# A hybrid encoder step on one core: order and forms of TensorE's work in the recurrent pair chain

### What is the reference?

```python
def _rwkv7_group(p, shift_prev, s0, mu, w0, w2, a0, a2, g2, k_k, k_a, r_k, lnx_g, lnx_b):
    prev = jnp.concatenate([shift_prev, pf[:, :-1]], axis=1)
    pm = pf + (prev - pf) * mu
    r, k, v = pm[..., :W], pm[..., W:2 * W], pm[..., 2 * W:o1]
    w = -jax.nn.softplus(-(w0 + jnp.tanh(wl) @ w2)) - 0.5
    decay = jnp.exp(-jnp.exp(w))
    a = jax.nn.sigmoid(a0 + al @ a2)
    g = jax.nn.sigmoid(gl) @ g2
    kk = heads(k * k_k)
    kk = kk / jnp.maximum(jnp.sqrt(jnp.sum(kk * kk, -1, keepdims=True)), 1e-12)
    k = k * (1.0 + (a - 1.0) * k_a)
    y, s_fin = _wkv_scan(rh, dh, kh, vh, kk, kk * ah, s0)
    ... # group norm of y, bonus sum(r * k * r_k) * v
    return (yn + bonus) * g, p[:, -1:], s_fin

def layer(h, ...):
    m = concat(rwkv7_group(h @ w_in), diff_attn(h @ w_in)) @ w_out
    h = _layer_norm(ALPHA * h + m, ln1_g, ln1_b)
    f = _peer(h)     # per token and head: top 16 of 128 x 128 keys,
                     # sum of gate * gelu(u_tab[idx] . h) * v_tab[idx], rows of 1024
    h = _layer_norm(ALPHA * h + f, ln2_g, ln2_b)
```

### What was edited?

Seven things, all in the main chain of a pair:

- In the levels the identity is added to JX instead of the old X to the product: `identity` puts a bfloat16 identity (128 weights, 64 columns broadcast over the chunks) into z's bank, z = I + JX, and the new block is X z. `keep_block` is gone. Two float32 products of 256 columns a level become one of bfloat16.
- The turning of kt, bt and v into token-major form, 24 small products ahead of the levels, goes into levels 1 to 3, 8 each.
- The next pair's three raw projections (24 products of 128x128 by 256 columns), one row after `mean`, the others after `variance`, are taken a product at a time: 12 beside the four chunks' three steps, 3 after `mean`, 9 after `variance`.
- The key norm's sum and its square root come before attention's projection (`qkv`) in TensorE's order, the bonus sum after it and before the grams.
- The order of the low-rank products, and the banks of most results, change.
- VectorE makes the first join block alone and starts the levels from it; the mask of the third gram and the other four joins come behind.
- ScalarE runs a one-column Sigmoid ahead of the pair's entry.

```diff
+        ident_h = sb("ident_h", [P, P], BF16)
+        eye_h = sb("eye_h", [P, CH], BF16)
...
-        RAW = ((1, 0), (2, 2), (0, 1))
+        RAW = ((1, 0, 0), (2, 0, SEG), (0, 1, 0))
...
+                        act.activation(warm[:, :], zeros[:, 0:1], ACT.Sigmoid)
...
                         yield "raw"
+                        tl.next(S["n2_full"])
+                        act.activation(a_t[:, 0:w], pm[:, 0, 0:w], ACT.Sigmoid, bias=par[:, A0 + j:A0 + j + 1]).then_inc(S["lo_sig"], 1)
+                        act.activation(nrm[:, 0:w], pm[:, 0, SEG:SEG + w], ACT.Sqrt).then_inc(S["nrm_ready"], 1)
                         yield "shifted"
...
-                        tl.next(S["n2_full"])
-                        act.activation(nrm[:, 0:w], pm[:, 0, 0:w], ACT.Sqrt).then_inc(S["nrm_ready"], 1)
...
+                            if l < 4:
+                                act.activation(tok[:, l - 1, 0:s.chunks, :], pm[:, 0, SEG:SEG + s.width].rearrange("p (c n) -> p c n", n=CH),
+                                               ACT.Copy).then_inc(S["tok_read"], 1)
...
-            def keep_block(bank, w, old):
-
-                pe.matmul(pm[:, bank, 0:w], ident[:, :], old.rearrange("p c n -> p (c n)")[:, 0:w], start=True, stop=False,
-                          skip_group_check=True)
+            def identity(s):
+
+                pe.matmul(pm[:, 1, 0:s.width].rearrange("p (c n) -> p c n", n=CH), ident_h[:, :],
+                          eye_h[:, None, :].to_broadcast([P, s.chunks, CH]), start=True, stop=False, skip_group_check=True)
...
-            def raw_row(s, j, x, bank):
+            def raw_rows(s, j):
 
                 k = set_number("rwkv", s, j)
                 pe.wait_ge(S[f"w{k % 2}"], weights_in(k))
-                dense(pm[:, bank, 0:s.width], lambda n: column(k, x)[:, n, :], lambda n: hT[:, n, 0:s.width]).then_inc(S["raw_full"], 1)
+                for x, bank, at in RAW:
+                    for n in range(KT):
+                        m = pe.matmul(pm[:, bank, at:at + s.width], column(k, x)[:, n, :], hT[:, n, 0:s.width], start=(n == 0), stop=(n == KT - 1),
+                                      skip_group_check=True)
+                        if n == KT - 1 and x != 1:
+                            m.then_inc(S["raw_full"], 2 if x == 2 else 1)
+                        yield
+
+            def take(rows, n):
+
+                for _ in range(n):
+                    next(rows, None)
...
-                                raw_row(s, j, x, bank)
+                            take(raw_rows(s, j), 3 * KT + 1)
                         enter(pe, "pe", kind, s, j)
                         c = slice(j * P, (j + 1) * P)
-                        for bank, m, x in ((0, lora_wa[0:64, c], wl_al[0:64, 0:w]), (2, lora_wa[64:128, c], wl_al[64:128, 0:w]),
-                                           (1, lora_g[:, c], gate_in[:, 0:w])):
-                            tl.next(S["raw_read"])
-                            pe.matmul(pm[:, bank, 0:w], m, x, start=True, stop=True).then_inc(S["lo_full"], 1)
+                        pe.matmul(pm[:, 2, 0:w], lora_wa[0:64, c], wl_al[0:64, 0:w], start=True, stop=True, skip_group_check=True)
+                        pe.matmul(pm[:, 2, SEG:SEG + w], lora_g[:, c], gate_in[:, 0:w], start=True, stop=True,
+                                  skip_group_check=True).then_inc(S["lo_full"], 1)
+                        tl.next(S["raw_read"], 2)
+                        pe.matmul(pm[:, 0, 0:w], lora_wa[64:128, c], wl_al[64:128, 0:w], start=True, stop=True, skip_group_check=True)
+                        tl.next(S["sq_ready"])
+                        pe.matmul(pm[:, 0, SEG:SEG + w], ones2[:, :], sq[:, 0:w], start=True, stop=True, skip_group_check=True).then_inc(S["n2_full"], 1)
+                        tl.next(S["raw_read"])
                         yield "raw"
-                        tl.next(S["sq_ready"])
+                        yield "shifted"
+                        tl.next(S["nrm_ready"])
                         tl.next(S["lo_sig"], 3)
-                        pe.matmul(pm[:, 0, 0:w], ones2[:, :], sq[:, 0:w], start=True, stop=True).then_inc(S["n2_full"], 1)
-                        yield "shifted"
+                        tl.next(S["rkk_ready"])
+                        pe.matmul(pm[:, 0, SEG:SEG + w], ones2[:, :], rkk[:, 0:w], start=True, stop=True, skip_group_check=True)
                         yield "decay"
...
                         tl.next(S["kr_ready"])
-                        tl.next(S["nrm_ready"])
                         for c in range(s.chunks):
                             x = per_head(1, c * P, P, bt[:, cols(s, c)], kr[:, c].rearrange("p a t -> p (a t)"))
                         x.then_inc(S["g_full"], 1)
                         for c in range(s.chunks):
+                            x = per_head(0, c * CH, CH, kr[:, c, 0, :], bt[:, cols(s, c)])
+                        x.then_inc(S["g_full"], 1)
+                        for c in range(s.chunks):
                             x = per_head(2, c * P, P, kt[:, cols(s, c)], kr[:, c].rearrange("p a t -> p (a t)"))
                         x.then_inc(S["g_full"], 1)
-                        for c in range(s.chunks):
-                            per_head(0, c * CH, CH, kr[:, c, 0, :], bt[:, cols(s, c)])
-                        pe.matmul(pm[:, 0, SEG:SEG + w], ones2[:, :], rkk[:, 0:w], start=True, stop=True).then_inc(S["g_full"], 1)
                         yield "grams"
-                        tl.next(S["g_read"])
-                        for n, src in enumerate((kt, bt)):
-                            for c in range(s.chunks):
-                                for h in halves():
-                                    x = pe.matmul(pm[h, 1, n * SEG + c * CH:n * SEG + (c + 1) * CH], src[h, cols(s, c)], ident[h, h],
-                                                  start=True, stop=True, skip_group_check=True)
-                        x.then_inc(S["tok_full"], 1)
-                        tl.next(S["g_read"])
-                        for c in range(s.chunks):
-                            for h in halves():
-                                x = pe.matmul(pm[h, 2, cols(s, c)], rkv[h, 2, cols(s, c)], ident[h, h],
-                                              start=True, stop=True, skip_group_check=True)
-                        x.then_inc(S["tok_full"], 1)
-                        tl.next(S["join_ready"])
-                        tl.next(S["tok_read"], 2)
                     elif kind == "levels":
                         for l in range(1, 6):
-                            w = s.width
-                            tl.next(S["x_first" if l == 1 else "x_ready"])
+                            if l == 1:
+                                tl.next(S["g_read"])
+                                identity(s)
+                                tl.next(S["x_first"])
+                            else:
+                                tl.next(S["x_ready"])
+                            if l == 2:
+                                tl.next(S["join_ready"])
                             for c in range(s.chunks):
-                                x = per_head(1, c * CH, CH, joins[:, l - 1, c, :], xm[:, c, :])
+                                x = per_head(1, c * CH, CH, joins[:, l - 1, c, :], xm[:, c, :], False, True)
                             x.then_inc(S["z_full"], 1)
-                            if l < 5:
-                                keep_block(2, w, xm)
-                            tl.next(S["xt_ready" if l > 1 else "bon_read"])
-                            keep_block(0, w, xt)
+                            if l == 1:
+                                tl.next(S["g_read"])
+                            if l == 1:
+                                tl.next(S["bon_read"])
+                            tl.next(S["xt_ready" if l > 1 else "xt_first"])
                             tl.next(S["z_read"])
                             if l < 5:
                                 for c in range(s.chunks):
-                                    x = per_head(2, c * CH, CH, xt[:, c, :], zs[:, c, :], False, True)
+                                    x = per_head(2, c * CH, CH, xt[:, c, :], zs[:, c, :])
                                 x.then_inc(S["xm_full"], 1)
+                                identity(s)
+                            if 2 <= l <= 4:
+                                tl.next(S["tok_read"])
                             for c in range(s.chunks):
-                                x = per_head(0, c * CH, CH, zs[:, c, :], xt[:, c, :], False, True)
+                                x = per_head(0, c * CH, CH, zs[:, c, :], xt[:, c, :])
+                            if l < 4:
+                                turned = (kt, bt, rkv[:, 2])[l - 1]
+                                for c in range(s.chunks):
+                                    for h in halves():
```

(89 more changed lines are left out.)

12 lines of the change are left out of this document (5 added, 7 removed).

### What did one profiled run look like?

How to read it: one execution, slowest core, us unless ns; L and a number is a source line. 1 busy time by engine, 2 the same in 40 slices (tenths; PEclk the granted TensorE clock), 3 DMA queues, 4 the chain that set the end, 5 groups by cost and what they waited for, 6 DMA issues and landing times.

```text
span 4256.7 us, 48972 instructions
## 1 busy us (share of the span) xinstructions
PE 2900.6 (68%) x18591; PEld 1603.7 (38%) x18591; DVE 2419.8 (57%) x5633; ACT 671.5 (16%) x1913; POOL 2403.5 (56%) x2194
## 2 busy tenths in 40 slices
PE   7886476876846777778567777767646665575566
PEld 5666354445513343355124443444112322230011
DVE  3327876664874554657945556559645455573411
ACT  3321122220111122101022222201001111000000
POOL 0001366664465656665666665664766776666765
PEclk9988677987978787878788886778867566777788
DMA  3125688888788878899898897898999999999998
GB/s 109 68 80 216 218 308 308 294 326 322 292 321 339 334 272 319 329 362 368 311 373 326 328 346 272 306 380 296 369 399 349 349 368 362 385 354 348 375 366 308
DMA packets 371523, 1325.36 MB, mean 311 GB/s; under 512 B 40188, under 2 KB 75416, under 8 KB 360152
## 3 DMA queue, kind: packets, MB, share of 16 engines
q0 software_dynamic: 314576, 1145.45, 71.5%
q1 hardware_dynamic: 56712, 176.79, 11.1%
HBM read 1310.53 MB, written 11.29 MB: 311 GB/s over the span
## 4 chain that ended last, share of the span: by engine, by line
PE 20%; issue 18%; POOL 10%; DVE 8%; DMA 7%; another core or an unknown queue 6%; ACT 2%; DVEq 0%; ACTq 0%; SPq 0%
PE pacc L1110 8%; POOL ring_v L752 5%; POOL ring_u L752 5%; DMA ring_v<-in_peer_v,idx_t 5%; PE pm L1085 4%; PE pm L1071 3%; DVE ring_u L1460 3%; DMA ring_u<-in_peer_u,idx 2%; PE pm L1302 1%; PE pm L1090 1%; PE pm L1316 1%; DVE arena L1714 1%; DVE arena L1715 1%; DVE arena L1717 1%
## 5 line engine op out<-in xcount | busy, mean ns | idle before, releaser
L752 POOL DMA_INDIRECT ring_u<-in_peer_u,idx x1088 | 1228.5, 1129 | 1153.0 <-DVE dots L1460 446.5
L1460 DVE CUSTOM_DVE_ANT_0 ring_u<-ring_u,h 128x1024 f32<-128x1024 f32 x1088 | 1292.1, 1224 | 472.3 <-DMA ring_u<-in_peer_u,idx 368.6
L752 POOL DMA_INDIRECT ring_v<-in_peer_v,idx_t x1042 | 1124.3, 1079 | 650.3 <-PE pacc L1110 311.4
L1110 PE MATMUL pacc<-ring_v,spread_w 128*32 128x512 f32 x4168 | 1037.3, 741 | 508.0 <-DMA ring_v<-in_peer_v,idx_t 318.4
L1110 PEld LDWEIGHTS pacc<-ring_v,spread_w 128*32 128x32 f32 x4168 | 169.3, 121 | 1097.3 <-DMA ring_v<-in_peer_v,idx_t 615.1
L1071 PE MATMUL pm<-hT,wts 128*128 128x256 f32 (+2 forms) x2656 | 548.0, 366 | 24.0 <-issue 10.2
L1085 PE MATMUL pm<-arena 64*64 64x64 f32 (+1 forms) x6256 | 381.0, 258 | 265.1 <-issue 159.2
L1071 PEld LDWEIGHTS pm<-hT,wts 128*128 128x128 f32 x2656 | 467.4, 209 | 142.3 <-issue 76.3
L1085 PEld LDWEIGHTS pm<-arena 64*64 64x64 f32 x6256 | 297.7, 158 | 434.0 <-issue 284.0
L1071 PE MATMUL pm<-wts,mixT 128*128 128x128 f32 (+1 forms) x1152 | 167.8, 294 | 56.7 <-issue 48.0
L1071 PE MATMUL pm<-wts,hT 128*128 128x384 f32 (+1 forms) x576 | 203.3, 508 | 4.5 <-DMA wts<-in_sets 4.5
(11 more groups left out here) (223 smaller groups left out, 2700.6 us busy)
## 6 DMA issues: line engine op xcount, KB each, us to landing
wts<-in_sets SPq DMA_DIRECT2D x82, 1536.0 KB
ring_u<-in_peer_u,idx POOLq DMA_INDIRECT x1088
ring_v<-in_peer_v,idx_t POOLq DMA_INDIRECT x1042
wts<-in_sets SPq DMA_DIRECT2D x11, 1024.0 KB
arena<-in_subkeys SPq DMA_DIRECT2D x5, 1024.0 KB
arena<-in_x_prompt SPq DMA_DIRECT2D x8, 512.0 KB
out<-arena SPq DMA_DIRECT2D x64, 64.0 KB
out<-h POOLq DMA_DIRECT2D x8, 512.0 KB
```

What stands on the lines that cost most here:

```text
L752: pool.indirect_dma_start(out=out, out_offset=None, in_=table, in_offset=bass.IndirectOffsetOnAxis(ap=index.bitcast(U32), axis=0)).then_in ...
L1110: x = pe.matmul(pacc[out, c, :], spread_w[:, blocks % 2, quad, place % EIGHTH, :], row[:, c * 512:(c + 1) * 512], start=(place == 0), stop ...
L1460: v.tensor_tensor_reduce(ring_u[:, row, :], ring_u[:, row, :], h1[:, g % 4, :], 1.0, 0.0, ALU.mult, ALU.add, dots[:, slot:slot + 1]).then_ ...
```

### What were the times without the change?

| | |
|---|---|
| median of 3 runs | 4258.2 us (4242.56 to 4262.54) |
| the profiled execution's own time | 4258.52 us |
| its span | 4256.7 us |
| granted TensorE clock, mean | 0.793 |
| PE busy, PEld busy | 2900.6 us (68%), 1603.7 us (38%) |
| DVE, ACT busy | 2419.8 us (57%), 671.5 us (16%) |
| POOL busy | 2403.5 us (56%) |
| HBM, mean over the span | 311 GB/s |
| `keep_block` products (L1090) | 360 records, 111.4 us busy |

### What was expected?

TensorE's chain was taken to bound the first segment, the gathers' rate to limit the later part; 34 us over four pairs plus about 24 us later made 58 off 4258, or 4200 us, 4150 to 4250 in 8 of 10 cases.

### What happened to the run time?

The kernel now needs 0.95% more time.

The changed kernel takes 4313.31 us (median of 26 runs, 4267.32 to 4355.33) against 4265.86 us (26 runs, 4236.09 to 4299.58) for the kernel before. The ratio is 1.0095, 95% interval 1.007 to 1.012. It is slower by 0.95%, where 1.4% faster was forecast (58 of 4258 us). Slow runs, those over 1.5% above the fastest of their kernel, are left out of every ratio here, but not of the medians.

A forecast was written before the change was run, and what follows sets the result against it.

The forecast's parts named there:

- The key norm saves 2.5 us a pair: First segment: of VectorE's 4.3 us wait a pair for the root, 2.5 us saved, TensorE having attention's projection meanwhile.
- The levels save 2.5 us a pair: First segment: without kept blocks 0.5 us saved a level, 2.5 us a pair, as ScalarE's copy will be waited for.
- the turned blocks 1 us: First segment: turned blocks and joins moved behind the start of the levels save about 1 us a pair.
- The projections save 3 to 4 us a pair: First segment: 12 products filling TensorE's waits between chunk steps save about 2 us, a shorter wait for variance's root 1 to 2.
- Beside the gathers the change saves 2 us a pair, 24 us: 12 later pairs of four chunks: gathers' pieces already fill the waits, so only 2 us a pair, about 24 us.
- my strongest counter-case: Beside the gathers: added handoffs stall sums and gathers 5 us in each of 12 pairs, 60 us, ending about 4285 us.

The follow-up runs named there:

- bonus product's wait moved: Changed kernel with TensorE's wait for root, sigmoids and bonus input, and the bonus product, behind the second half of attention's projection: 4303.0 us, ratio 1.0068.
- all three put back: Changed kernel with levels, projections and key norm put back as in the kernel before: 4235.56 us, ratio 1.0002.

### Why was the prediction wrong?

The main cause of the slowdown is the place of the key norm, and in it one thing: TensorE was told to take the root before it goes on to the second half of attention's projection, while in ScalarE's own order the second sigmoid and the root still stood behind the copy of that projection's first half. Moving just these two ScalarE instructions ahead of the copy took the kernel from 1.0095 (1.007 to 1.012), or 1.0101 when timed again, to 0.9997 (0.9962 to 1.0032) of the kernel before: one per cent, the whole loss. The start of GpSimd's first gather, which ends the quiet first segment, came 24 to 29 us earlier. With the key norm's order put back and the rest of the change kept the ratio was 1.0047 (1.0001 to 1.0093). With that order and the small rests alone (banks, order of the low-rank products and of the state's products, the bonus sum ahead of the grams, a one-column Sigmoid) in the kernel before it was 1.0141 (1.0081 to 1.02), and with the rests alone 1.0002 (0.9963 to 1.0041).

In the first segment the mechanism is shown: TensorE stood 2.78 us for the root in each of the four pairs, and does not with the two instructions moved. Beside the gathers, from 480 to 4400 us, neither TensorE nor its weight loads waited more than 5.5 us in all for the root, in two profiles of the changed kernel. One per cent is some 42 us, so about a third to a half of the gain from moving the two instructions lies behind the first gather, and through which wait it came is not shown.

The Trainium skill (PSUM — Partial Sum Buffer, Engine vs sequencer instructions) says "ScalarE/VectorE/GpSimdE queues are strict FIFO". The trace agrees: the sum that the root reads was made by 110.6 us, yet ScalarE idled 5.09 us until the copy that stood ahead of it in its order at 115.91, and did the sigmoid and the root right behind it.

How the loss splits. Columns: the first gather, by one profile each; the median less the first gather; that less the same of the kernel before in the same group (4265.86, 4214.55, 4273.0 and 4225.72 us, all less 398.6).

| kernel | first gather, us | behind it, us | against before, us |
|---|---|---|---|
| before | 398.6 | 3867 | 0 |
| changed | 405.0 | 3908 | +41 |
| changed, timed again | 400.5 | 3925 | +50 |
| bonus product's wait moved | 392.0 | 3911 | +37 |
| ScalarE's root ahead of its copy | 376.2 | 3854 | +27 |
| key norm put back | 383.3 | 3848 | +32 |
| levels put back | 401.5 | 3855 | +39 |
| projections put back | 425.8 | 3863 | +47 |
| levels and projections put back | 419.5 | 3836 | +20 |
| all three put back | 407.6 | 3828 | +1 |

By the intervals of the ratios the last column is good to 11 us in the changed kernel's row and to 15 to 25 us in the others; worked from the ratios in place of the medians its entries move by up to 18 us. So it bears no fine comparison. The first column repeated within 4.5 us. The forecast took 58 us off 4258: 34 in the first segment, 24 behind it. Its parts for a pair add up to 9 to 10 us and not to the 8 to 9 that it went on with, which is nothing beside what follows. Its steps, one by one:

- "The key norm saves 2.5 us a pair of the first segment, as VectorE waits 4.3 us for the root." This is the step that failed. I counted on TensorE having attention's projection to do meanwhile, and did not look where the root stands on ScalarE. VectorE's wait of 17.3 us for the root in four pairs became one of 18.9 us for the sigmoid ahead of it, and TensorE got a new one of 11.1 us for the root. Putting the order back brought the first gather 17 to 22 us forward, so the part cost 4 to 5 us a pair. With levels and projections put back as well it was 12 us (407.6 against 419.5), 3 us a pair. Done on all engines it would have gained: 376.2 against 383.3 us is 7 us, or 1.8 us a pair, near the 2.5 I had counted.
- "The levels save 2.5 us a pair, the turned blocks 1 us." They gained nothing. From ScalarE's first copy of z (I + JX in a level) to the first state step the four pairs took 74.8 us against 59.1 before, with the turned products moved in. With ScalarE's root ahead of its copy the same stretch takes 67.8 us, so 7 of the 16 us more were the key norm's. Putting the levels back left the first gather where it was (401.5 against 400.5 and 405.0). The kept blocks had covered ScalarE's copy of z. Without them TensorE waits: 0.57 us in a quiet level and up to 1.4 us where ScalarE is at attention's exponentials, 12.7 us in the four pairs.
- "The projections save 3 to 4 us a pair." Right, and somewhat too small. Put back in whole rows they cost 21 to 25 us up to the first gather, 5 to 6 us a pair. The variance's root waited 2.66 us after its predecessor in place of 6.38.
- "Beside the gathers the change saves 2 us a pair, 24 us." Wrong in sign. Every version with a part of the change comes out 20 to 50 us worse there: the key norm's order alone about 20, levels and projections together about 30 (27 and 32 in two kernels). This is the side that my strongest counter-case had named, at 60 us, but for other stalls: levels waiting for turned blocks, and TensorE waiting for the key's square, which cost 2.1 us in one wait of the changed kernel.

Why the kernel loses behind the first gather even with ScalarE's root ahead of its copy (the mended kernel) is not settled. TensorE's wait for the copy of z went from 22.5 us to 118.1 us in the changed kernel and 127.9 us in the mended one. But the loss does not follow it: with the levels put back the wait was 28.9 us and the loss behind the gather about 39 us, with the key norm put back 163.6 us and about 32 us. Kept blocks alone, without the other levels' edits, were not run. The mean granted clock does not settle it either: the changed kernel had 0.790 against 0.795 for the kernel before in its group, but with the levels put back it was 0.806 against 0.802, and that kernel too was slower. In the mended kernel, 22 us won before the first gather and some 27 lost behind it end at no difference.

### What carries over to other kernels?

An operation moved ahead on one engine is ahead only if every engine on its way has it ahead: before a wait is put on one engine, check where the awaited operation stands in the fixed order of the engine that does it. A product that seems wasted may cover the time in which another engine copies a result; price what waits behind it, not only its own busy time. And price a chain's gain apart for the stages where it runs alone and where other work is woven in: here the same edits gained 22 us in the one and gave them back in the other.

### What did the runs show of the hardware?

TensorE was busy at a granted clock of 1.00 (110.5 to 115.8 us) and then stood 2.78 us, still at 1.00. In its next 0.9 us of work the grant was 0.56, and over the sixteen records of attention's projection, which took 6.64 us, the mean was 0.80, a mix of the two levels (1.2 and 2.4 GHz). The same sixteen took 5.32 us at 1.00 in the kernel before, and in the run with the root ahead of the copy, where nothing stood. So the stand of 2.78 us was followed by 1.3 us more in this half; in the other three pairs the half behind the stand took 7.01, 6.84 and 7.02 us.

A switch of ScalarE's function table took 1.28 us each time, and the next function began at once: load at 116.84, root at 118.14. The Trainium skill (ScalarE: Activation LUTs, What ACT_TABLE_LOAD costs) states 1283 ns for the load, which the trace bears out, and 1380 ns of drain beside it, for which there is no room here.
